# VectorE block transposes in place of transposing DMAs, and p's spectrum kept in SBUF

## The edit

Five things change together.

- The four transposing DMAs of a tile become VectorE transposes of 32x32 blocks. Such an instruction transposes only within blocks, so blocks have to be regrouped over partitions first: the input tile is read from DRAM already regrouped (`sp_x4`), the other three go out to DRAM and come back with four loads (`regroup`). The weights' rows are permuted on the host to match the resulting channel order. `ab` is split into its two branches, and the Fourier gate runs one tile further ahead.
- The row scales (rstd) of the spectral stage are kept and regrouped by one small matmul pair per request group, so the main stage no longer squares its input.
- `p`'s spectrum is written from SBUF to SBUF (`GP`), one frequency per partition, and its units read it there.
- The units of `s` get four load buffers (was two), three pairs of PSUM banks (was two), three natural and six mirror store buffers; their stores move from ScalarE's to GpSimd's queue. The units of `p` come every 2 tiles (was 3).
- `Win` is split in `WinA` and `WinG` (the merge gates' weights), and `WinG` is loaded in the last pairs of the spectral stage, since `GP` lies in its place.

```diff
-TILE_OF = {78 + 3 * J: J for J in range(17)}
-PRO = {-4: range(17, 22), -3: range(22, 27), -2: range(27, 31), -1: range(31, 35)}
+TILE_OF = {77 + 2 * J: J for J in range(17)}
+PRO = {-4: range(17, 23), -3: range(23, 29), -2: range(29, 35)}
...
-        TB = lambda J: (6, 7) if J < 17 or J % 2 == 0 else (0, 1)
+        TB = lambda J: (6, 7) if J < 17 else ((6, 7), (0, 1), (2, 5))[(J - 17) % 3]
...
         def g_store(act, w):
             act.wait_ge(a_d, 2 * w + 2)
             c0 = 2 * (w % 32)
-            act.dma_start(out=gd['ps'[w // 32]][:, c0:c0 + 2, :], in_=GS[w % 3]).then_inc(s_gs[w % 3], 16)
+            if w < 32:
+                for cc in range(2):
+                    for par in range(2):
+                        act.dma_start(out=GP[64 * par + c0 + cc:64 * par + c0 + cc + 1, :, :], in_=GS[w % 3][par:128:2, cc, :]).then_inc(s_gs[w % 3], 16)
+            else:
+                act.dma_start(out=gds[:, c0:c0 + 2, :], in_=GS[w % 3]).then_inc(s_gs[w % 3], 16)
...
+            if 57 <= v < 66:
+                k = v - 58
...
+                    pool.dma_start(out=WinG[k], in_=w_in[k * 128:(k + 1) * 128, 384 + GM_OFF:5888]).then_inc(s_win, 16)
...
+        def sp_x4(sp, dst, f, loaded):
+            x4 = rows_of([xp, xs[0], xs[1]], f).rearrange("(a i) (q c) -> q i a c", a=4, q=4)
+            for q in range(4):
+                sp.dma_start(out=dst[32 * q:32 * q + 32], in_=x4[q]).then_inc(loaded, 16)
...
+        def regroup(sp, dst, via, landed):
+            v4 = via.rearrange("(a i) (q c) -> q i a c", a=4, q=4)
+            for q in range(4):
+                sp.dma_start(out=dst[32 * q:32 * q + 32], in_=v4[q]).then_inc(landed, 16)
+
+        def block_transpose(dve, dst, src, done):
+
+            dve.transpose(out=dst.rearrange("p k (a i) -> p a k i", a=4), in_=src.rearrange("p a (k j) -> p a k j", j=32)).then_inc(done, 1)
...
         def pe_main(pe):
             pe.wait_ge(s_win, 16 * 16)
+            pe_rstd(pe, 1)
+            pe.wait_ge(r_ev, 2)
...
-            pe.wait_ge(m_mt, 16 * i)
+            pe.wait_ge(m_mt, i)
...
+        def dve_xn(dve, f):
+            x, xn = (XP[f], XQ[f]) if f < 4 else (XP[0], XN)
+            dve.wait_ge(*((m_xp[f], 64) if f < 4 else (m_xe, 64 * (f - 3))))
+            W(dve, m_ht, f if f >= 4 else 0)
+            for a in range(4):
+                dve.scalar_tensor_tensor(out=xn[:, 256 * a:256 * a + 256], in0=x[:, a, :], scalar=RSA[:, 4 * f + a:4 * f + a + 1], in1=gn_b, op0=ALU.mult, op1=ALU.mult).then_inc(m_xn, 1)
+
+        def dve_hT(dve, f):
+            dve.wait_ge(m_xn, 4 * f + 4)
+            W(dve, m_g, 6 * (f - 5) + 6)
+            block_transpose(dve, HT[f % 5], (XQ[f] if f < 4 else XN).rearrange("p (a c) -> p a c", a=4), m_ht)
...
                 if M:
-                    dve_norm(dve, i, 4, BS[0][1], RDC, THC, AB[:, 384:640], m_pvc, m_gc, m_rdc, m_nmc, m_abc)
+                    dve_norm(dve, i, 4, BS[0][1], RDC, THC, AB[:, 384:640], m_pvc, m_gc, m_rdc, m_nmc, m_abc, m_caw)
                 dve_unit(dve, i, 1)
+                if A:
+                    dve.wait_ge(m_fm, 64 * (n + 1))
+                    W(dve, m_y, 6 * i + 2)
+                    block_transpose(dve, FT, FB2, m_ft)
+                if O:
+                    dve.wait_ge(m_mgm, 64 * i)
+                    W(dve, m_o, 2 * (i - 1))
+                    block_transpose(dve, MTP, MG2, m_mt)
+                if M:
+                    dve.wait_ge(m_nam, 64 * (i + 1))
+                    W(dve, m_y, 6 * (i - 1) + 4)
+                    block_transpose(dve, ABT[:, 0:3, :], ABN2, m_abt)
                 dve_unit(dve, i, 2)
...
                 if i >= 1:
                     sp.wait_ge(m_a, 4 * i)
-                    W(sp, m_o, 2 * (i - 1))
-                    sp.dma_start_transpose(out=MTP, in_=MG).then_inc(m_mt, 16)
...
+                    W(sp, m_mgm, 64 * (i - 1))
+                    sp.dma_start(out=dmg[:, :], in_=MG).then_inc(m_mgw, 16)
+                if 0 <= i < NT_ALL:
+                    sp.wait_ge(m_abn, i + 1)
+                    W(sp, m_nam, 64 * i)
+                    sp.dma_start(out=dan[:, :], in_=AB[:, 0:384]).then_inc(m_naw, 16)
+                if i >= 1:
+                    sp.wait_ge(m_mgw, 16 * i)
+                    W(sp, m_mt, i - 1)
+                    regroup(sp, MG2, dmg, m_mgm)
+                if 0 <= i < NT_ALL:
+                    sp.wait_ge(m_naw, 16 * (i + 1))
+                    W(sp, m_abt, i)
+                    regroup(sp, ABN2, dan, m_nam)
```

More of the change, by code:

```diff
@@ L159 @@
 N_YB = [sum(4 if k < 64 else 8 for k in range(n + 1) if k % 2 == n % 2) for n in range(NT_ALL)]
-GST = [sum(w % 3 == r for w in range(32)) for r in range(3)]
-GST_ALL = [sum(w % 3 == r for w in range(64)) for r in range(3)]
+N_GS = [sum((4 if k < 32 else 1) for k in range(w) if k % 3 == w % 3) for w in range(64)]
+GST = [sum(4 for w in range(32) if w % 3 == r) for r in range(3)]
+GST_ALL = [sum((4 if w < 32 else 1) for w in range(64) if w % 3 == r) for r in range(3)]
 def build_nc():
@@ L186, in build_nc @@
     ymd = [nc.dram_tensor("ym%d" % s, [128, L - H, 196], BF16).ap() for s, (L, H) in enumerate(SEQ_LH)]
-    gd = {k: nc.dram_tensor("gd_" + k, [128, 64, 392], BF16).ap() for k in 'ps'}
+    gds = nc.dram_tensor("gd_s", [128, 64, 392], BF16).ap()
+    dmg = nc.dram_tensor("dmg", [128, D], BF16).ap()
+    dan = nc.dram_tensor("dan", [128, 384], BF16).ap()
+    dac = nc.dram_tensor("dac", [128, 256], BF16).ap()
+    dfb = nc.dram_tensor("dfb", [128, 384], BF16).ap()
     kmd = nc.dram_tensor("kmd", [3, 128, 512], BF16).ap()
@@ L213, in build_nc @@
         o_L, o_T, o_M = 88064, 121856, 142336
-        Win = [at('Win%d' % k, 11008 * k, [128, 5504], BF16) for k in range(8)]
+        WinA = [at('WinA%d' % k, 4864 * k, [128, GM_OFF], BF16) for k in range(8)]
+        WinG = [at('WinG%d' % k, 38912 + 6144 * k, [128, 3072], BF16) for k in range(8)]
+        GP = at('gp', 37888, [128, 64, 392], BF16)
         Wo = at('Wo', o_L, [128, 8, D], BF16)
@@ L247, in build_nc @@
         gmm_t = at('gmm_t', o_M + 75264, [128, 8], F32)
-        SA = ring('sa', [o_M + 75328 + 32 * i for i in range(4)], [128, 2], F32)
-        SS = ring('ss', [o_M + 73216 + 32 * i for i in range(4)], [128, 1], F32)
+        SA = at('sa', o_M + 77760, [128, 2 * NPAIR], F32)
+        REP = ring('rep', [o_M + 78688, o_M + 79200], [128, 128], F32)
+        RSA = at('rsa', o_M + 80736, [128, 512], F32)
         SSF = ring('ssf', [o_M + 75520 + 32 * i for i in range(2)], [128, 1], F32)
@@ L277, in build_nc @@
         MTP = at('mT', o_M + 69344, [128, 8, 128], BF16)
-        XP = [XE, XL[0], XL[1], at('xp3', o_M + 39712, [128, D], F32)]
+        GCS = ring('gcs', [o_M + 35872, o_M, o_M + 4096, o_M + 8192], [128, 2, 2, 392], BF16)
+        YMS = at('yms', o_M + 59104, [128, 24, 196], BF16)
+        YNS = ring('yns', [o_M + 68512 + 1568 * i for i in range(3)], [128, 4, 196], BF16)
+        XP = ring('xp', [o_M, o_M + 4096, o_M + 8192, o_M + 39712], [128, 4, 256], F32)
+        MG2 = at('mrg2', o_M + 78688, [128, 4, 256], BF16)
+        ABN2 = at('abn2', o_T + 17408, [128, 4, 96], BF16)
+        ABC2 = at('abc2', o_T + 18176, [128, 4, 64], BF16)
+        FB2 = at('fb2', o_T + 18688, [128, 4, 96], BF16)
         XQ = [XN] + ring('xq', [o_M + 24576 + 2048 * i for i in range(3)], [128, D], BF16)
@@ L296, in build_nc @@
         s_gs = [sem('g_stored%d' % i) for i in range(3)]
-        s_gc = [sem('g_loaded%d' % i) for i in range(2)]
         s_yn = [sem('y_natural_stored%d' % i) for i in range(2)]
         s_ym = [sem('y_mirror_stored%d' % i) for i in range(3)]
+        s_gcs = [sem('gs_loaded%d' % i) for i in range(4)]
+        s_yns = [sem('ys_natural_stored%d' % i) for i in range(3)]
+        s_yms = [sem('ys_mirror_stored%d' % i) for i in range(6)]
         s_rneg = sem('R_negated')
@@ L310, in build_nc @@
         m_xp = [sem('xp_loaded%d' % i) for i in range(4)]
-        m_hp = [sem('hTp_landed%d' % i) for i in range(4)]
+        m_mgw, m_naw, m_caw, m_fw = sem('mrg_in_dram'), sem('abn_in_dram'), sem('abc_in_dram'), sem('fb_in_dram')
+        m_mgm, m_nam, m_cam, m_fm = sem('mrg_regrouped'), sem('abn_regrouped'), sem('abc_regrouped'), sem('fb_regrouped')
+        m_abt2 = sem('abT_ca_transposed')
         s_rc = sem('R_copied')
@@ L403, in pe_unit2 @@
                 pe.wait_ge(a_ht, 2 * NTILE)
-            pe.wait_ge(s_gc[J % 2], 16 * N_GC[J])
-            done = J if J <= 17 else J - 1
+            if J == 0:
+                for r in range(3):
+                    pe.wait_ge(s_gs[r], 16 * GST[r])
+            if J < 17:
+                done = J
+                rhs = lambda p, kk, s_, ri: GP[64 * p:64 * p + 64, 2 * j + kk + 32 * s_, 196 * ri:196 * ri + 196]
+            else:
+                pe.wait_ge(s_gcs[(J - 17) % 4], 16 * N_GCS[J])
+                done = max(17, J - 2)
+                rhs = lambda p, kk, s_, ri: GCS[(J - 17) % 4][64 * p:64 * p + 64, kk, s_, 196 * ri:196 * ri + 196]
             W(pe, t_ea, T_A[done])
```

(135 more changed lines are left out.)

233 lines of the change are left out of this document (109 added, 124 removed).

## The program it belongs to

```python
h = rmsnorm(x, g_norm)
z = h @ w_in                                     # 1024 -> 5888
u_f, gate_f, qkv_na, gate_na, q_ca, gate_ca, g_merge = split(z)
y_f  = (fft2(u_f, axes=(positions, group channels)).real * silu(gate_f)) @ w_f_out
y_na = (neighborhood_attention(qkv_na, rpb) * silu(gate_na)) @ w_na_out
y_ca = (memory_attention(q_ca, kv(mem)) * silu(gate_ca)) @ w_ca_out
gm = sigmoid(g_merge)                            # three gates of 1024 channels
x = x + (gm[0] * y_f + gm[1] * y_na + gm[2] * y_ca) @ w_out
out = rmsnorm(x, g_final)
```

## Where the time went without the edit

| | |
|---|---|
| time, median of 3 runs | 4620.06 us (4242.86 to 4796.72) |
| profiled execution, its own time | 4237.94 us |
| its span, slowest core | 4236.4 us (cores 4218.1 to 4236.4) |
| TensorE busy | 3982.8 us, 94% |
| VectorE busy | 2551.9 us, 60% |
| ScalarE busy | 1950.2 us, 46% |
| chain that ended last | TensorE 88%, DMA 8% |
| DMA packets | 561362, of which 460384 under 512 B |
| HBM read, written | 274.34 MB, 93.59 MB |

### Profiler output for the unedited kernel

The page is one execution under the profiler, slowest core; times in us unless marked ns, Lnnn a source line. Parts: engine busy times, 40 slices in busy tenths (PEclk is TensorE's granted clock), DMA queues, the critical chain, the costliest instruction groups (busy, mean ns, idle before and its releaser), DMA issues.

```text
span 4236.4 us, 101207 instructions; the slowest of 8 cores (4218.1 to 4236.4 us)
## 1 busy us (share of the span) xinstructions
PE 3982.8 (94%) x34368; PEld 2355.6 (56%) x34368; DVE 2551.9 (60%) x4653; ACT 1950.2 (46%) x3935; POOL 325.7 (8%) x561
## 2 busy tenths in 40 slices
PE   5667579999999999999999999999999999999998
PEld 3444345555555555555555555555555555555554
DVE  5667436665665666666566666666665666666565
ACT  4445334444444444444444444444444444444443
POOL 2221100000000000000000000000000000000000
PEclk9899789999999999999999999999999999999999
DMA  8999844333333433433333333334333433433332
GB/s 223 256 250 296 219 107 94 89 82 89 94 83 83 95 89 83 88 94 83 83 95 89 86 87 94 87 80 94 89 85 86 97 88 80 92 89 86 85 82 59
DMA packets 561362, 456.50 MB, mean 108 GB/s; under 512 B 460384, under 2 KB 497440, under 8 KB 552224
## 3 DMA queue, kind: packets, MB, share of 16 engines
q1 hardware_dynamic: 516096, 337.47, 34.5%
q0 software_dynamic: 25904, 86.86, 7.1%
q10 hardware_dynamic: 18864, 25.70, 1.7%
HBM read 274.34 MB, written 93.59 MB: 87 GB/s over the span
## 4 chain that ended last, share of the span: by engine, by line
PE 88%; DMA 8%; issue 1%; DVE 1%; ACT 1%; POOL 0%; SPq 0%; ACTq 0%; DVEq 0%; POOLq 0%
PE ps L758 45%; PE ps L764 11%; PE ps L798 11%; PE ps L782 10%; PE ps L793 3%; PE ps L900 3%; DMA gd_p<-gs 2%; DMA gc<-gd_p 2%; PE ps L893 1%; PE ps L374 1%; DMA ym<-ym 1%; DMA rs<-c_rt 1%; PE ps L822 1%; DMA Wf<-w_in 1%; DMA ebs<-eb 0%
## 5 line engine op out<-in xcount | busy, mean ns | idle before, releaser
L758 PE MATMUL ps<-Win,hT 128*128 128x512 bf16 (+2 forms) x10240 | 2108.7, 353 | 1.7 <-ACT Pn L978 1.7
L758 PEld LDWEIGHTS ps<-Win,hT 128*128 128x128 bf16 x10240 | 978.0, 98 | 859.6 <-issue 5.9
L1018 DVE SCALAR_TENSOR_TENSOR tr<-tr,ps 128x512 f32<-128x512 f32 x512 | 352.5, 688 | 736.5 <-ACT tr L919 731.1
L919 ACT ACTIVATE tr<-ps 128x512 f32<-128x512 f32 x512 | 304.5, 595 | 532.2 <-PE ps L758 532.2
L764 PE MATMUL ps<-hT,Win 128*128 128x128 bf16 x8192 | 527.4, 221 | 11.2 <-ACT yn L442 11.2
L764 PEld LDWEIGHTS ps<-hT,Win 128*128 128x128 bf16 x8192 | 476.1, 99 | 42.2 <-issue 12.7
L798 PE MATMUL ps<-Wo,mT 128*128 128x512 bf16 x2048 | 488.4, 382 | 8.6 <-DMA mT<-mrg 7.5
L1018 DVE SCALAR_TENSOR_TENSOR ta<-ta,ps 128x512 f32<-128x512 f32 x256 | 176.1, 688 | 275.0 <-ACT ta L919 274.2
L798 PEld LDWEIGHTS ps<-Wo,mT 128*128 128x128 bf16 x2048 | 190.5, 98 | 229.1 <-issue 13.2
L919 ACT ACTIVATE ta<-ps 128x512 f32<-128x512 f32 x256 | 153.4, 599 | 354.1 <-PE ps L758 354.1
L966 ACT ACTIVATE Pn<-ps 128x512 bf16<-128x512 f32 x512 | 264.9, 605 | 78.8 <-PE ps L793 78.8
(11 more groups left out here) (114 smaller groups left out, 4420.5 us busy)
## 6 DMA issues: line engine op xcount, KB each, us to landing
xl<-xp SPq DMA_DIRECT2D x66, 512.0 KB, 3.8
x<-xp SPq DMA_DIRECT2D x32, 1024.0 KB, 13.7
x<-xs SPq DMA_DIRECT2D x32, 1024.0 KB, 14.1
yp<-xl POOLq DMA_DIRECT2D x64, 512.0 KB, 3.1
xe<-xs SPq DMA_DIRECT2D x64, 512.0 KB, 4.0
xl<-xs SPq DMA_DIRECT2D x64, 512.0 KB, 3.9
ys<-xl POOLq DMA_DIRECT2D x64, 512.0 KB, 3.1
xe<-xp SPq DMA_DIRECT2D x61, 512.0 KB, 4.0
```

Source lines behind the costliest of these rows:

```text
L758: mm = pe.matmul(bk[bank][:, 0:n_], lhsT=h[:, k, :], rhs=Win[k][:, col:col + n_], start=(k == 0), stop=(k == 7))
L919: act.activation(out=dst, in_=bk[BG[u % 2]], func=AF.Tanh, scale=0.5).then_inc(m_t, 1)
L1018: dve.scalar_tensor_tensor(out=dst, in0=dst, scalar=1.0, in1=bk[BY], op0=ALU.add, op1=ALU.mult).then_inc(m_m, 1)
```

## On the chip

Run time went up by 3.1%.

The change makes the kernel slower. It takes 4365.5 us (median of 4 runs, 4362.68 to 4387.03) against 4237.62 to 4242.86 us before, a ratio of 1.0306 with a 95% interval of 1.0249 to 1.0364.

The account below looks back on a forecast made before the run. TensorE was taken to bound the main stage, the DMA engines a stage ahead of it. 24 + 35 - 10 - 9 = 40 us off 4242.86 us gave about 4203 us, range 4130 to 4330 us.

Parts of the forecast that it names:

- TensorE bounds the main stage and was never idle in it: Main stage, 2000 to 3000 us: TensorE busy 999.33 us at clock 1.00, about 28 us per 128-token tile.
- VectorE goes from 17 to about 22 us of 28 and that fits: Main stage, per tile: VectorE's added transposes, priced per column like other work, take about 4 us and still fit.
- The round trip takes 6 to 7 us, the attention output has 10 us, so 1 us is left, and the stalls sum to 9 us: Main stage: store, regrouping load and VectorE transpose nearly fit before unit 2; stall 0.07 us per tile, 9 us in all.
- The rival, 1.2 us late in each tile, 4348 us: Main stage: DRAM round trip, VectorE waiting in program order, costs 154 us over 128 tiles; slower by over 2%: 0.22.
- 49 us gained ahead of the main stage: Ahead of the main stage: 24 and 35 us won, 10 us lost, so full tiles start about 49 us earlier.
- 24 us from 6.4 MB less to load: Ahead of the main stage, DMA-bound: 32 loads of p's spectrum, 196 KB each, go away; 24 us at some 270 GB/s.
- 10 us for the gate weights at the end: Ahead of the main stage: the gate weights arrive last and the main stage waits for all of them, 10 us lost.
- 35 us from the larger rings: Units of s, 477 to 583 us: more load buffers, bank pairs and store buffers win back about 35 of 60 idle us.

## Looking back

### Why the prediction was wrong

It said 4203 us, with 4130 to 4330 us; the kernel takes 4365.5 us, 3.1% more than before. The main cause is SyncE's queue: the neighbourhood output now makes its way to TensorE through a store, four loads and a VectorE transpose, and on that queue they stand in program order behind the stores, waits and loads of two other tensors, the gated Fourier output and the merged branches. So it arrives too late. With the three transposing DMAs put back and all else as changed, the 128 tiles took 3606.1 us and not 3714.7 us; with only the gated Fourier output's transfers moved to GpSimd's queue, 3639.8 us.

- *TensorE bounds the main stage and was never idle in it.* Right, and it is why a delay there costs in full: 0.83 us in each of 128 tiles are 106 us.
- *VectorE goes from 17 to about 22 us of 28 and that fits.* Right: the transposes take 4.0 us per tile, as estimated, and VectorE is busy for 717 us in 1000 (612 before), 21 us per tile. With the Fourier output's transfers on GpSimd's queue it was busy for 733 us, and TensorE for 99.4% of the time.
- *The round trip takes 6 to 7 us, the attention output has 10 us, so 1 us is left, and the stalls sum to 9 us.* This is the step that failed. The trip was priced as if it had the queue to itself. In a tile of the trace the attention output had the 10 us, from its last matmul at 1521.55 us to 1531.45 us, when TensorE could have used it; normalising and gating took the first 2.1 us. From the end of the gated product (1523.60 us) to the end of the transpose (1532.14 us) the trip then took 8.5 us. 3.6 us of them lie between its store and its first load, where SyncE waits for another tensor's store and issues that tensor's four loads; and that store had itself gone out 2.0 us late, behind the Fourier output's. Each load costs 0.43 us of issue. The stalls were 106 us.
- *The rival, 1.2 us late in each tile, 4348 us.* It had VectorE waiting in program order for the trip through DRAM, not SyncE's queue, and was given 0.22. Its sum came near by luck: 154 us of stalls where 106 were lost, and 49 us gained ahead of the main stage where 6 were lost. What showed the queue could be read ahead of the run: the kernel before issues one transposing DMA per tensor, the diff one store and four loads each, with waits between, all in one queue.
- *24 us from 6.4 MB less to load.* They did not show in the time: at 400 us both kernels had started 840 of the 1024 projection matmuls. p's half ended 14 us later, held up by the stores from SBUF to SBUF, four per pair: ScalarE waited 94.9 us for them, and with one store to DRAM per pair that half ended 35 us earlier. By 400 us those 14 us were made good, and no more.
- *10 us for the gate weights at the end.* Mis-sized, as far as the trace shows. After 400 us, while they were loaded, the last 184 projection matmuls fell 27.6 us behind. TensorE waited 28.0 us there for ScalarE (before, 0.4 us), and ScalarE for stores of s's spectrum (25.7 us) and loads of s's tokens (19.6 us), neither of which stands among its waits before. No run moved these loads alone.
- *35 us from the larger rings.* From the last spectral projection to the first tile 124.1 us passed before and 102.7 us after, 21 us less. TensorE's waits for the loads of s's spectrum fell from 34.5 to 19.2 us and those for the mirrored output's copies out of PSUM from 23.4 to 11.8 us. So the direction was right and the size was not; no run isolates it.
- *The end of the kernel* was not in the sum. There 8.2 us were lost: in the last tile TensorE waits 12.2 us for the transposed merged branches, before 7.6 us.

In all, the tiles start 6 us later, not 49 us earlier.

The Trainium skill, "DMA: Bandwidth & Descriptors", "Anatomy of one DMA", puts the fixed cost of one DMA on GpSimd's path at about 2 us, most of it until the write is confirmed. On SyncE's queue the trace is near that: 1.6 and 1.9 us for two stores of 96 KB, 2.3 us for that of 256 KB. On GpSimd's own queue one of those 96 KB stores took 3.1 us, which is more. The same page, "Rules for kernel authors", says that spreading DMAs over issuing engines adds no bandwidth and only saves issue time of the sequencer; here the issue time, and the waits in order that go with it, were a large part of the path, and moving one trip gave 72 us.

### What to carry to other kernels

Before a transposing DMA is replaced by a store and loads, write down the issuing queue's timeline for one tile, every issue and every wait in program order, and read the arrival from that; the transfer's own latency says too little. A queue that waits for one store holds up every transfer behind it, so put independent round trips on different queues (one moved trip gave 72 us here). Issuing all stores ahead of the first wait may do the same; no run here tried it. Where an engine is busy 100% of a steady stage, less than a microsecond of lateness per tile is paid in every tile. And a large load that is moved to the end of a stage which the DMA engines already fill has to be priced there.

### What was not expected of the hardware

- One of the regrouping loads (128 pieces) takes 0.43 us of SyncE's queue whether it moves 24 KB (`fb`, `abn`) or 64 KB (`mrg`). A copy of 32 bytes from DRAM to DRAM took 0.61 us, so few bytes don't make an issue cheap.
- Four tiny copies, 2.6 us of issue on a closed loop, lengthened a tile by 6.1 us. TensorE's granted clock was 0.93 to 0.94 where it had been 1.00, and the matmuls right behind each stop were slower.
- A pair's spectrum written into two SBUF rows per half, 128 DMAs of 49 KB in all, landed after 12.1 us each in the median. One store of 196 KB to DRAM took 13.5 us in the kernel before, so four small ones were no relief: ScalarE, with three buffers to fill, waited 94.9 us for them, and 35.9 us when the stores to DRAM were put back into the changed kernel.
